# Squares of N in the chunk inverse evicted by VectorE, those of M by ScalarE

## The diff under test

At points 3 to 6 the copy of N's square out of FA moves from ScalarE to VectorE, in the same point, ahead of the addition to the product. It signals a semaphore of its own, Ni, and TensorE waits for Ni as well as for Mi before the next step. VectorE also waits for P0 at point 3, since its copy writes the buffer that the first sum read.

```diff
@@ pe_F
             else:
                 if i == 1:
                     e.wait_ge(S("P0"), s + 1)
+                if i < 5:
+                    e.wait_ge(S("Ni"), 4 * s + i)
                 e.wait_ge(S("Mi"), 5 * s + i)
@@ act_F
         elif 3 <= pt <= 7:
             i = pt - 3
             b_ = (i + 1) % 2
-            if i < 4:
-                e.activation(out=m.mN[b_], in_=FAu, func=AF.Copy)._wait_ge(S("sqN"), 4 * s + i + 1)
             e.activation(out=m.mM[b_], in_=FCu, func=AF.Copy)._wait_ge(S("sqM"), 5 * s + i + 1).then_inc(S("Mi"), 1)
@@ dve_F
-        elif 4 <= pt <= 7:
+        elif 3 <= pt <= 7:
             i = pt - 3
             a_, b_ = i % 2, (i + 1) % 2
-            if i == 1:
+            if i <= 1:
                 e.wait_ge(S("P0"), s + 1)
-            else:
+            if i < 4:
+                e.tensor_copy(out=m.mN[b_], in_=FAu)._wait_ge(S("sqN"), 4 * s + i + 1).then_inc(S("Ni"), 1)
+            if i == 0:
+                return
+            if i > 1:
                 e.wait_ge(S("Pi"), 4 * s + i - 1)
             e.tensor_tensor(out=m.mI[b_], in0=FBu, in1=m.mI[a_], op=ALU.add)._wait_ge(S("mulP"), 5 * s + i).then_inc(S("Pi"), 1)
```

## What the kernel has to compute

```python
def step(state, inp):
    r_t, w_t, k_t, v_t, a_t, b_t = inp
    sa = jnp.einsum('bhvk,bhk->bhv', state, a_t)
    state = (state * w_t[:, :, None, :] + sa[..., None] * b_t[:, :, None, :]
             + v_t[..., None] * k_t[:, :, None, :])
    y = jnp.einsum('bhvk,bhk->bhv', state, r_t)
    return state, y
```

## The kernel as it stood

| | us |
|---|---|
| median of 3 runs | 4393.19 |
| lowest, highest | 4385.29, 4414.07 |
| the profiled execution | 4396.34 |
| its span, slowest core | 4394.8 |
| TensorE matmuls busy | 3655.1 (83%) |
| VectorE busy | 2631.1 (60%) |
| ScalarE busy | 1634.8 (37%) |
| GpSimd busy | 218.4 (5%) |

### Its profile

The page is one execution under the profiler, slowest core; times in us unless marked ns, Lnnn a source line. Parts: engine busy times, 40 slices in busy tenths (PEclk is TensorE's granted clock), DMA queues, the critical chain, the costliest instruction groups (busy, mean ns, idle before and its releaser), DMA issues.

```text
span 4394.8 us, 109345 instructions; the slowest of 8 cores (4366.0 to 4394.8 us)
## 1 busy us (share of the span) xinstructions
PE 3655.1 (83%) x45300; PEld 1806.1 (41%) x45300; DVE 2631.1 (60%) x6508; ACT 1634.8 (37%) x3302; POOL 218.4 (5%) x347
## 2 busy tenths in 40 slices
PE   1288878789999999998798978777888888888688
PEld 1134434344444444444343434333444444444233
DVE  3336676665666566663455765667766666676345
ACT  2333434344444444442001443434444444444001
POOL 2100000000000000001000000000000000000010
PEclk9889999999999999999899989889999999999899
DMA  9931212032434343336846342112222222222693
GB/s 176 132 63 34 42 24 48 20 65 56 85 63 83 70 76 71 71 67 130 182 99 156 138 129 48 32 30 47 38 47 40 47 53 40 49 48 53 128 174 134
DMA packets 238735, 339.55 MB, mean 77 GB/s; under 512 B 83456, under 2 KB 192288, under 8 KB 229792
## 3 DMA queue, kind: packets, MB, share of 16 engines
q0 software_dynamic: 137136, 170.81, 26.3%
q1 hardware_dynamic: 88624, 149.16, 10.7%
q10 hardware_dynamic: 12480, 12.58, 1.0%
HBM read 431.96 MB, written 71.32 MB: 115 GB/s over the span
## 4 chain that ended last, share of the span: by engine, by line
PE 56%; DVE 17%; issue 11%; ACT 8%; DMA 4%; POOLq 1%; POOL 1%; DVEq 1%; ACTq 0%; SPq 0%
PE pb L106 40%; PE pF L106 8%; PE pR L106 7%; DMA big<-yabT 2%; DVE big L1577 2%; ACT big L1111 2%; POOLq L513 1%; ACT big L1113 1%; DVE big L1414 1%; DVE big L1373 1%; DVE big L1418 1%; ACT big L1148 1%; DMA big<-w_in 1%; POOL big L1737 1%; ACT big L1043 1%
## 5 line engine op out<-in xcount | busy, mean ns | idle before, releaser
L106 PE MATMUL pb<-big 128*128 128x512 bf16 (+4 forms) x10608 | 2556.7, 384 | 274.8 <-DMA big<-yabT 60.4
L106 PEld LDWEIGHTS pb<-big 128*128 128x128 bf16 (+2 forms) x10608 | 938.3, 99 | 1354.1 <-issue 267.6
L106 PE MATMUL pF<-big 64*64 64x64 bf16 (+2 forms) x16104 | 606.8, 211 | 12.9 <-DVE big L1376 6.6
L106 PE MATMUL pR<-big 64*64 64x64 bf16 (+1 forms) x13080 | 491.8, 204 | 112.7 <-DVE big L1418 96.9
L106 PEld LDWEIGHTS pF<-big 64*64 64x64 bf16 (+1 forms) x16104 | 381.6, 110 | 407.0 <-issue 267.4
L106 PEld LDWEIGHTS pR<-big 64*64 64x64 bf16 (+1 forms) x13080 | 314.4, 110 | 423.3 <-DVE big L1418 186.6
L1558 DVE TENSOR_TENSOR big<-big 128x512 f32<-128x512 f32 x224 | 154.0, 691 | 312.1 <-ACT big L1120 216.2
L1148 ACT ACTIVATE big<-pb 128x512 f32<-128x512 f32 x240 | 143.9, 600 | 367.3 <-PE pb L106 367.3
L1373 DVE TENSOR_TENSOR big<-pF,big 128x512 bf16<-128x512 f32 x256 | 176.3, 689 | 166.0 <-PE pF L106 165.7
L1042 ACT ACTIVATE big<-pF 128x512 bf16<-128x512 f32 x256 | 152.7, 596 | 298.5 <-PE pF L106 297.8
L1043 ACT ACTIVATE big<-pR 128x512 bf16<-128x512 f32 x320 | 190.4, 595 | 166.0 <-PE pR L106 166.0
(11 more groups left out here) (212 smaller groups left out, 3661.0 us busy)
## 6 DMA issues: line engine op xcount, KB each, us to landing
big<-w_in POOLq DMA_DIRECT2D x162, 512.0 KB, 5.9
big<-w_ada POOLq DMA_DIRECT2D x96, 512.0 KB, 8.9
big<-x SPq DMA_DIRECT2D x32, 1024.0 KB, 8.6
sgT<-big SPq DMA_DIRECT2D x192, 128.0 KB, 2.5
big<-sgT SPq DMA_DIRECT2D x192, 128.0 KB, 6.4
big<-w_out POOLq DMA_DIRECT2D x32, 512.0 KB, 27.4
xmid<-big SPq DMA_DIRECT2D x16, 1024.0 KB, 4.9
yabT<-big SPq DMA_DIRECT2D x96, 128.0 KB, 2.2
```

The lines of the kernel that those rows point to most:

```text
L106: return self._carry(self.e.matmul(out, lhsT, rhs, start=start, stop=stop))
```

## A guess before measuring

TensorE was taken to bound the kernel in the two chunk stages. 33 us lost behind VectorE less 20 us gained behind ScalarE gave 13 us slower, rounded down to 8: 4401 us, within 4372 to 4432 us.

## Timing with the edit

The edit cost 0.95% of the run time.

The kernel with the change is slower by 0.95%: the ratio to the kernel before is 1.0095, 95% interval 1.0051 to 1.0139. On the median of 4393.19 us before, that is about 4435 us, from runs of 4433.98 and 4436.57 us. The profiled execution took 4433.98 us, with a span of 4432.4 us on core 4.

A forecast was written before the change was run, and what follows sets the result against it.

The forecast's parts named there:

- ScalarE's gain: ScalarE 0.5 to 0.6 us earlier behind N: TensorE's waits on L1088 12 us shorter, on L1115 8 us; 20 us gained.
- The loss behind VectorE's queue: VectorE reaches the key norm and the scaled key later because of its copies: 33 us lost.
- evicting both squares at once is worth little: Chunk inverse: evictions of one step no longer run in sequence; TensorE waited for M's only 9 times, 4.9 us.
- TensorE's extra waits are free: TensorE's queue: the added wait instructions for Ni were taken to cost nothing.
- The scaled key of point 6: L1496, awaited 31 times, where VectorE had been idle: 0.13 us lost per wait, 4 us.
- The key norm of point 4: L1492, behind a copy in 64 periods: 31 lose 0.6 us, 19 us; the other 33 may lose 0.3 us, 10 us.
- The strongest way named for a slower result: Four copies a period not absorbed; a third of their 154 us reaches TensorE through L1492, L1496, L1522, L1418: about 4445 us.

## Review

### Why the prediction was wrong

The change moves four evictions a period, those of N's squares, from ScalarE to VectorE. The prediction was 4401 us, 4372 to 4432 us, with a sum of 33 us lost behind VectorE's queue less 20 us gained behind ScalarE's, 13 us, rounded down to 8. The kernel came out 0.95% slower (0.51 to 1.39%), about 4435 us: the direction was right and the loss, about 42 us, over five times too small, just outside the range.

**Main cause.** VectorE's queue became 0.6 us longer at four places of each period, ahead of results that TensorE waits for, and in layer 1 the matmuls behind these waits ran slower. TensorE waited 14.5 us longer in the chunk stage of layer 0 and 17.2 us longer in that of layer 1, and in layer 1 the same matmuls took 12.7 us more at a granted clock of 0.922 instead of 0.933. That VectorE's time is enough shows in a kernel in which VectorE did as much unneeded work at the same places, while ScalarE evicted both squares as before: it was 1.25% slower (0.86 to 1.65%). The largest single part comes from the copy of point 6. With this copy alone on VectorE the kernel was 0.70% slower (0.52 to 0.88%). The wait for the scaling of the key behind it rose by 8.6 us in all, but the chunk stage of layer 1 grew by 27.8 us: the granted clock fell from 0.933 to 0.913, and the same matmuls took 26.0 us more.

**The steps that failed.** Two terms of the sum make the difference between the 13 us that it gave and the 42 us measured: ScalarE's gain, taken at 20 us, was 6 us in the waits, and the lower granted clock in layer 1, taken at nothing, cost 12.7 us. The loss behind VectorE's queue, taken at 33 us, came out at 33.5 us by luck: the wait on the key norm was 16.5 us too high, and the scaled key and two waits that had no term made up for it.

Point by point:

- **That evicting both squares at once is worth little** was right. Dense matmuls stand between the squares and the next step, and TensorE had waited only 4.9 us for the eviction of M.
- **That TensorE's extra waits are free** was right: with the semaphore and the waits alone the ratio was 1.0005 (0.9979 to 1.0030).
- **The scaled key of point 6, taken at 0.13 us per wait, 4 us in all, was too low.** The mechanism was named, but its size assumed that VectorE had been idle there and would take in most of the copy. In the change this wait rose by 7.7 us, from 39.0 to 46.7 us. With this copy alone it grew over the 30 waits of layer 1's chunk stage by 0.28 us each (mean of one wait 1.25 us before, 1.54 us with the copy): 19 of them by 0.09 us, and 11 by the full 0.6 us or a little more (core 1). And the price of a wait was taken as its length. With this copy alone the stage lost about three times the added length (27.8 us for 8.6 us), and in the change layer 1's stage lost 31 us for 17.2 us of added waits.
- **The clock had no term in the sum, and cost 12.7 us in layer 1.** Layer 1's chunk stage ran at 0.933 already in the kernel before, with a wait of about 1.3 us for the scaling of the key in 31 of its 32 periods. These numbers could have said that longer waits there may cost more than themselves.
- **The key norm of point 4, 29 us, was too high.** Its wait rose by 12.5 us, from 27.8 to 40.3 us on the cores of the two pages. The sum let all 64 periods lose, and in 16 of them TensorE still did not wait for it (48 waits, before 31). With the copies of points 3 and 4 alone, layer 0 lost 11 us and the whole kernel 0.20% (from 0.03% faster to 0.44% slower).
- **Waits that had no term:** the squared output behind point 4 (about 8 us more) and the root of the output norm behind point 5 (about 6 us more). With the copy of point 5 alone the second of them rose by about 3 us in the whole (2.0 to 5.2 us) and the kernel was 0.33% slower (0.07 to 0.58%).
- **ScalarE's gain, 20 us, was too high.** The wait on the squared key (L1088) fell by 5.7 us, 24 to 21 times, instead of by 12 us. That on L1115, taken to give back 8 us, stayed at 59.2 us after 59.6 us: relieving ScalarE did not make it shorter. In the time of the kernel the gain may be somewhat larger: the kernel with unneeded work on VectorE, in which ScalarE was not relieved, took 0.3% more than the change, 13 us, but the two intervals overlap.

The strongest way named for a slower result was that VectorE's copies are not absorbed and reach TensorE through four awaited results of VectorE, for about 4445 us. It is in the main what happened, and its price was nearer than the forecast, in part by luck: it had no clock in it either, and the waits on two of its four results did not grow (30.2 to 29.5 us and 96.9 to 97.6 us).

What stays open: whether the clock fell because of the longer waits, or because of how they fell among the other idle stretches. Most of the added time at half clock begins at the longer waits for the scaling of the key, but no run lengthened them without VectorE's work. That the copy of point 6 brings both is shown. It is also open why the change, which holds this copy and three others, had the higher clock of the two (0.922 beside 0.913).

### What to carry to other kernels

Before work moves to an engine because it is less busy or works in parallel, look at what stands behind it in that engine's queue and who waits for that. The copy of point 6, 0.6 us of VectorE a period, cost layer 0's chunk stage nothing that shows (1677.5 us beside 1677.0), where TensorE's first instruction that waits for the scaling of the key comes three points later. It cost layer 1's stage 27.8 us, where a matmul that overwrites the same PSUM bank stands ahead of the dense matmuls of that very point. A wait can be for a buffer to come free and not for a value: read in the kernel which it is, since such a matmul might be put elsewhere (not tested here). And where a stage already runs at a granted clock below that of the others, as layer 1's did (0.933 beside 0.976), an added wait of TensorE can cost more than its length.

### What the runs showed of the hardware

- With the copy of point 6 alone on VectorE, waits of TensorE lengthened by 8.6 us in all went with 26.0 us more of busy time for the same matmuls in layer 1's chunk stage: its granted clock fell from 0.933 to 0.913, and the time at half clock rose from 181 to 241 us. Half-clock stretches that begin during such a wait or within 3 us after it rose from 6 to 8 per core to 18 to 20. I had not expected idle stretches under 2 us to go with such a change.
- More work on VectorE does not by itself bring the clock down. With the copies of points 3 and 4 on VectorE layer 1's stage had a clock of 0.939 and was 4.1 us shorter, although VectorE had more to do. That is no gain that can be told from the spread: the cores of a kernel with VectorE's work as before ranged from 1351.7 to 1360.3 us.
- 256 additional semaphore waits in TensorE's queue cost nothing that can be measured: ratio 1.0005 (0.9979 to 1.0030).
- A copy of 128x512 from float32 PSUM to bf16 took 0.69 us on VectorE (687 ns) and 0.60 us on ScalarE (596 ns).
